# Residue subtractions of the split weights moved from VectorE to GpSimd, and the convolution's steps regrouped

### What is the reference?

```python
xn = rmsnorm(h, norm_mix[i])
proj = xn @ w_in[i]
q, k, v, f_logit, conv_in, g_attn, g_conv = jnp.split(proj, list(split_at), axis=-1)
log_f = jax.nn.log_sigmoid((f_logit + b_forget[i]).astype(jnp.float32))
attn = fox_attention(q..., k..., v..., log_f)          # 8 heads of 64, causal, blocks of 128 queries
branch_a = attn @ w_attn_out[i]
branch_c = conformer_conv(conv_in, conv_w[i], ...)     # GLU, conv of 31 taps, LayerNorm, SiLU, matmul
merged = jax.nn.sigmoid(g_attn) * branch_a + jax.nn.sigmoid(g_conv) * branch_c
h = h + merged @ w_o[i]
h = h + moe_ffn(rmsnorm(h, norm_ffn[i]), ...)          # top 4 of 32 experts
```

### Which lines change?

The residues of blocks 1 and 2 stay on VectorE (`V_LOW = 2`); those of blocks 3 to 17 are computed by GpSimd. Of the four halves of the branch weights' residues, GpSimd computes the first half of each matrix and VectorE the second. Each engine has a semaphore of its own for them (`w_low_v`, `w_low_p`, `out_low_v`, `out_low_p`). On VectorE all 31 taps of channel groups 0 and 1 (62 steps) come right behind the first GLU and ahead of the forget gate's steps; the second GLU and 15 taps of groups 2 and 3 (30 steps) follow ahead of the first softmax, and the other 16 taps (32 steps) go into units 0 to 3, eight steps each.

```diff
--- before.py
+++ after.py
@@ -115,11 +115,11 @@
             buf = w_parts_b[:, 0, part, :] if n % 3 == 2 else w_parts_a[:, n % 3, part, :]
             return buf.rearrange("p (k c) -> p k c", k=KD)
 
-        def low_part(dve, n):
-
-            dve.wait_ge(s["w_high"], n)
-            nc.vector.tensor_tensor(w_part(n, 1), ring_low[:, n % FRONT, :].rearrange("p (k c) -> p k c", k=KD),
-                                    w_part(n, 0), ALU.subtract).then_inc(s["w_low"], 1)
+        def low_part(eng, ops, n, done):
+
+            eng.wait_ge(s["w_high"], n)
+            ops.tensor_tensor(w_part(n, 1), ring_low[:, n % FRONT, :].rearrange("p (k c) -> p k c", k=KD), w_part(n, 0),
+                              ALU.subtract).then_inc(s[done], 1)
 
         conv_parts = x_parts_r[:, :, 0:KA, :]
 
@@ -130,11 +130,11 @@
             first = OUT_HIGH[m] if part == 0 else OUT_SLOT[m]
             return ring_parts[:, first:first + 2, :].rearrange("p s (k n) -> p (s k) n", n=D)
 
-        def out_low(dve, m, half):
-
-            dve.wait_ge(s["out_high"], 2 * m + half + 1)
-            nc.vector.tensor_tensor(ring_parts[:, OUT_SLOT[m] + half, :], ring_low[:, OUT_SLOT[m] + half, :],
-                                    ring_parts[:, OUT_HIGH[m] + half, :], ALU.subtract).then_inc(s["out_low"], 1)
+        def out_low(eng, ops, m, half, done):
+
+            eng.wait_ge(s["out_high"], 2 * m + half + 1)
+            ops.tensor_tensor(ring_parts[:, OUT_SLOT[m] + half, :], ring_low[:, OUT_SLOT[m] + half, :],
+                              ring_parts[:, OUT_HIGH[m] + half, :], ALU.subtract).then_inc(s[done], 1)
 
         def gate_part(c, part):
 
@@ -147,12 +147,16 @@
             ops.tensor_tensor(gate_part(c, 1)[:, cols], ring_low[:, c, cols], gate_part(c, 0)[:, cols],
                               ALU.subtract).then_inc(s[done], 1)
 
+        V_LOW = 2
+
         def wait_low(eng, n):
 
             if n == 0:
                 eng.wait_ge(s["block_done"], 1)
+            elif n <= V_LOW:
+                eng.wait_ge(s["w_low_v"], n)
             else:
-                eng.wait_ge(s["w_low"], n)
+                eng.wait_ge(s["w_low_p"], n - V_LOW)
 
         w_o_sb = view(wide, 0, 8192, "p (k n) -> p k n", k=KD)
         x_parts = wide[:, 0:3072].bitcast(BF16).rearrange("p (t s d) -> p t s d", t=NT, s=3)
@@ -274,7 +278,7 @@
         chunk_dma = [sem(f"chunk_dma{n}") for n in range(RING)]
         pgate_dma = [sem(f"pgate_dma{n}") for n in range(PLE_CHUNKS)]
 
-        names = """attn_high out_high out_low silu_out conv_high pg_high pg_low_p pg_low_v x_high x_low w_high w_low consts params_turned params_ready sumsq mean_sq rstd normed x_turned hnT_ready
+        names = """attn_high out_high out_low_p out_low_v silu_out conv_high pg_high pg_low_p pg_low_v x_high x_low w_high w_low_v w_low_p consts params_turned params_ready sumsq mean_sq rstd normed x_turned hnT_ready
             block_done block_out forget_done f_neg f_exp f_ln f_steps cum_steps cum_q_ready z_ready
             conv_step head_scored scores_done row_max probs_exp probs_norm rows_recip probs_turned probsT_ready pv_done attn_ready
             conv_turned ln_step ln_pow ln_ready ln_back silu_arg silu_ready gates_sig
@@ -621,7 +625,11 @@
             const(nc.gpsimd.memset(reg_f[:, 0:512], 0.0))
             assert n[0] == N_CONST, n[0]
 
+            for n in range(V_LOW + 1, NB):
+                low_part(pool, nc.gpsimd, n, "w_low_p")
             power("ln_step", 4, stat[:, 28:30], stat[:, 26:28], "ln_pow")
+            for m in range(2):
+                out_low(pool, nc.gpsimd, m, 0, "out_low_p")
             power_rows(1)
             pool.wait_ge(s["part_a"], 2 * NT - 1)
             nc.gpsimd.tensor_tensor(rows_ffn[1], rows_ffn[1], x_parts[:, 1, 0, :],
@@ -783,7 +791,7 @@
                 for m in range(KD):
                     for k in range(KA):
                         if m == 0:
-                            pe.wait_ge(s["out_low"], 2 * mat + k // 2 + 1)
+                            pe.wait_ge(s["out_low_p" if k < 2 else "out_low_v"], mat + 1)
                             pe.wait_ge(s[ready], counts[k])
                         for q, (wp, xp) in enumerate(((0, 0), (0, 1), (1, 0))):
                             last = nc.tensor.matmul(bank[first_bank + m // 2][:, (m % 2) * T:(m % 2 + 1) * T],
@@ -1247,8 +1255,9 @@
                 rows = slice(half * 4, half * 4 + 4)
                 nc.vector.tensor_tensor(x_parts_r[:, 1, rows, :], hnT[:, rows, :], x_parts_r[:, 0, rows, :],
                                         ALU.subtract).then_inc(s["x_low"], 1)
-            for n in range(1, 4):
-                low_part(dve, n)
+            for n in range(1, V_LOW + 1):
+                low_part(dve, nc.vector, n, "w_low_v")
+
 
             dve.wait_ge(s["consts"], N_CONST)
             nc.vector.memset(cum_base[0:H, :], 1.0).then_inc(s["cum_steps"], 1)
@@ -1261,27 +1270,23 @@
                 nc.vector.tensor_tensor(z, z, glu_sig, ALU.mult).then_inc(s["z_ready"], 1)
                 dve.wait_ge(s["z_ready"], b + 1)
 
-            def convolve(first, count):
-
-                for n in range(first, min(first + count, 4 * TAPS)):
-                    b, j, m = n // (2 * TAPS), n % (2 * TAPS) // 2, 2 * (n // (2 * TAPS)) + n % 2
-                    if n == 2 * TAPS:
-                        glu(1)
-                    if j:
-                        dve.wait_ge(s["conv_step"], n - 1)
-                        ins = nc.vector.scalar_tensor_tensor(out=conv[:, m, :], in0=z_pad[:, m, j:j + T],
-                                                             scalar=tap(j, m), in1=conv[:, m, :], op0=ALU.mult,
-                                                             op1=ALU.add)
-                    else:
-                        ins = nc.vector.tensor_scalar(conv[:, m, :], z_pad[:, m, 0:T], tap(0, m), cb[:, m:m + 1],
-                                                      ALU.mult, ALU.add)
-                    ins.then_inc(s["conv_step"], 1)
-
-            LATER = 10
+            def convolve(b, taps):
+
+                for j in taps:
+                    for m in (2 * b, 2 * b + 1):
+                        n = 2 * TAPS * b + 2 * j + m % 2
+                        if j:
+                            dve.wait_ge(s["conv_step"], n - 1)
+                            ins = nc.vector.scalar_tensor_tensor(out=conv[:, m, :], in0=z_pad[:, m, j:j + T],
+                                                                 scalar=tap(j, m), in1=conv[:, m, :], op0=ALU.mult,
+                                                                 op1=ALU.add)
+                        else:
+                            ins = nc.vector.tensor_scalar(conv[:, m, :], z_pad[:, m, 0:T], tap(0, m), cb[:, m:m + 1],
+                                                          ALU.mult, ALU.add)
+                        ins.then_inc(s["conv_step"], 1)
+
             glu(0)
-            for n in (4, 5, 6):
-                low_part(dve, n)
-                convolve((n - 4) * LATER, LATER)
+            convolve(0, range(TAPS))
 
             dve.wait_ge(s["forget_done"], 1)
             nc.vector.tensor_scalar(f_tmp[:, 0, :], bank[2][0:H, 0:T], b_f[:, 0:1], None,
@@ -1290,9 +1295,6 @@
             nc.vector.tensor_scalar(f_tmp[:, 1, :], f_tmp[:, 0, :], 0.0, None, ALU.min).then_inc(s["f_steps"], 1)
             nc.vector.scalar_tensor_tensor(out=f_tmp[:, 2, :], in0=f_tmp[:, 0, :], scalar=-1.0, in1=f_tmp[:, 0, :],
                                            op0=ALU.mult, op1=ALU.max).then_inc(s["f_steps"], 1)
-            for n in (7, 8, 9):
-                low_part(dve, n)
-                convolve((n - 4) * LATER, LATER)
             dve.wait_ge(s["f_ln"], 1)
             nc.vector.tensor_tensor(f_tmp[:, 5, :], f_tmp[:, 1, :], f_tmp[:, 4, :],
                                     ALU.subtract).then_inc(s["f_steps"], 1)
@@ -1319,10 +1321,9 @@
             spread(0)
             spread(1)
 
-            for n in (10, 11, 12):
-                low_part(dve, n)
-                convolve(6 * LATER + (n - 10) * 8, 8)
-            TAPS_FIRST, TAPS_UNIT = 6 * LATER + 3 * 8, 7
+            TAPS_FIRST, TAPS_UNIT = 15, 4
+            glu(1)
+            convolve(1, range(TAPS_FIRST))
 
             def softmax(u):
                 b, hp, qb = u % 2, u // 2, u % 2
@@ -1343,6 +1344,8 @@
                     last = nc.vector.tensor_scalar(probs[:, b, hh, 0:nk], probs[:, b, hh, 0:nk],
                                                    sm_stat[:, b, hh:hh + 1], None, ALU.mult)
                 last.then_inc(s["probs_norm"], 1)
+                if u == 6:
+                    out_low(dve, nc.vector, 0, 1, "out_low_v")
                 if u:
                     take_attention(dve, u - 1)
 
@@ -1368,11 +1371,7 @@
 
             for u in range(8):
                 softmax(u)
-                if FIRST_GATE + 3 + u < NB:
-                    low_part(dve, FIRST_GATE + 3 + u)
-                if u >= 6:
```

(6 more changed lines are left out.)

### What does the profiler show before the change?

How to read it: one execution, slowest core, us unless ns; L and a number is a source line. 1 busy time by engine, 2 the same in 40 slices (tenths; PEclk the granted TensorE clock), 3 DMA queues, 4 the chain that set the end, 5 groups by cost and what they waited for, 6 DMA issues and landing times.

```text
span 1211.7 us, 16189 instructions
## 1 busy us (share of the span) xinstructions
PE 1092.6 (90%) x6806; PEld 521.2 (43%) x6806; DVE 318.7 (26%) x603; ACT 190.6 (16%) x350; POOL 27.3 (2%) x40
## 2 busy tenths in 40 slices
PE   7998879999999988888888888888888888888987
PEld 6986768533333333333333333333333333333336
DVE  4895648431111111111111111111111111111136
ACT  4443242220010100000000000100000000000032
POOL 2000000100000000000000000000000000000031
PEclk8997989999999999999999999999999999999998
DMA  9941057769999999999999999999999999999960
GB/s 295 301 142 71 1 183 268 293 249 425 426 429 427 429 427 429 428 429 427 430 427 430 427 431 426 431 427 430 427 431 427 429 429 428 428 428 426 428 256 35
DMA packets 52674, 439.66 MB, mean 363 GB/s; under 512 B 5004, under 2 KB 23972, under 8 KB 27557
## 3 DMA queue, kind: packets, MB, share of 16 engines
q1 hardware_dynamic: 52356, 438.19, 87.1%
q10 hardware_dynamic: 288, 1.05, 0.2%
HBM read 438.17 MB, written 1.05 MB: 362 GB/s over the span
## 4 chain that ended last, share of the span: by engine, by line
DMA 53%; PE 35%; DVE 8%; ACT 2%; issue 2%; SPq 0%; POOL 0%; POOLq 0%; ACTq 0%; DVEq 0%
DMA ring_low<-in_w_up 53%; PE bank L349 16%; PE bank L370 4%; PE bank L690 4%; DVE reg_d L1272 3%; PE bank L809 2%; PE bank L789 2%; DVE w_parts_a L121 1%; PE bank L316 1%; PE bank L380 1%; PE bank L956 1%; DVE w_parts_b L121 1%; DMA reg_c<-in_conv_w 1%; ACT w_parts_a L1008 0%; PE bank L720 0%
## 5 line engine op out<-in xcount | busy, mean ns | idle before, releaser
L349 PE MATMUL bank<-ring_low,wide 128*64 128x512 f32 x2016 | 455.5, 596 | 58.0 <-DMA ring_low<-in_w_up 54.9
L349 PEld LDWEIGHTS bank<-ring_low,wide 128*64 128x64 f32 x2016 | 137.8, 136 | 356.6 <-issue 235.8
L370 PE MATMUL bank<-ring_high,wide 128*64 128x512 f32 x1024 | 226.8, 595 | 21.3 <-ACT wide L438 21.3
L415 DVE TENSOR_SCALAR wide<-bank 128x512 f32<-128x512 f32 x32 | 22.1, 692 | 462.4 <-PE bank L349 462.4
L370 PEld LDWEIGHTS bank<-ring_high,wide 128*64 128x64 f32 x1024 | 70.7, 137 | 155.9 <-issue 127.9
L419 DVE TENSOR_SCALAR wide<-bank 128x512 f32<-128x512 f32 x32 | 22.1, 692 | 226.0 <-PE bank L349 226.0
L432 ACT ACTIVATE wide<-bank 128x256 f32<-128x256 bf16 x32 | 12.3, 384 | 356.6 <-PE bank L326 356.6
L316 PEld LDWEIGHTS bank<-sel,wide 128*128 128x128 bf16 x1536 | 53.8, 118 | 24.7 <-issue 24.7
L380 PE MATMUL bank<-wide 64*128 64x512 f32 x256 | 63.9, 616 | 0.0
L690 PE MATMUL bank<-x_parts_r,w_parts_a 128*128 128x256 f32 x480 | 62.6, 292 | 0.0
L690 PEld LDWEIGHTS bank<-x_parts_r,w_parts_a 128*128 128x128 f32 x480 | 61.0, 200 | 1.3 <-issue 1.3
(11 more groups left out here) (232 smaller groups left out, 726.6 us busy)
## 6 DMA issues: line engine op xcount, KB each, us to landing
ring_high<-in_w_down SPq DMA_DIRECT2D x64, 2048.0 KB, 21.8
ring_low<-in_w_up SPq DMA_DIRECT2D x64, 2048.0 KB, 25.6
ring_low<-in_w_gate SPq DMA_DIRECT2D x62, 2048.0 KB, 24.4
ring_low<-in_w_in SPq DMA_DIRECT2D x18, 1024.0 KB, 10.2
wide<-in_w_o SPq DMA_DIRECT2D x2, 2048.0 KB, 7.6
ring_low<-in_w_ple_gate SPq DMA_DIRECT2D x4, 1024.0 KB, 17.7
ring_low<-in_w_attn_out SPq DMA_DIRECT2D x1, 2048.0 KB, 7.8
ring_low<-in_w_conv_out SPq DMA_DIRECT2D x1, 2048.0 KB, 7.5
```

The lines of the kernel that those rows point to most:

```text
L349: last = nc.tensor.matmul(dst[n * 64:(n + 1) * 64, :], xT[:, GROUP * c + kk, :], at[:, col + n * HALF:col + (n + 1) * HALF], start=False, ...
L370: last = nc.tensor.matmul(bank_y[n * 64:(n + 1) * 64, :], hT[:, k % 4, (k // 4) * 64:(k // 4 + 1) * 64], ring_slot(slot)[:, kk * D + n * H ...
L415: nc.vector.tensor_scalar(g_clip, bank_g[:, :], SWIGLU_LIMIT, None, ALU.min).then_inc(s["gclip_ready"], 1)
```

### How fast was the old version?

| | |
|---|---|
| time, median of 3 runs | 1211.93 us (1209.3 to 1213.83) |
| the profiled execution's own time | 1213.83 us |
| its span | 1211.7 us |
| TensorE busy | 1092.6 us (90%) |
| VectorE busy | 318.7 us (26%) |
| ScalarE busy | 190.6 us (16%) |
| GpSimd busy | 27.3 us (2%) |

### Did it help?

Slower: a run takes 1.7% more time than it did.

The changed kernel takes 1232.24 us (median of 4 runs, 1230.41 to 1233.03) against 1211.84 us (median of 4 runs) before: the ratio is 1.0171, with a 95% interval of 1.0149 to 1.0192. It is slower by 20.4 us. The profiled spans differ by as much (1211.7 and 1232.3 us).

A forecast was written before the change was run, and what follows sets the result against it. VectorE was taken to set the pace from about 54 us, held by GpSimd's subtractions: +24 us at the first softmax turn, +4 and -6 us behind it, +22 us in all, so 1233 us, range 1214 to 1244.

The forecast's parts named there:

- That VectorE sets the pace: Before the experts, from about 54 us: VectorE sets the pace; TensorE's first turn of probabilities starts after 4.91 us idle behind it.
- That the two engines do not overlap: GpSimd subtractions beside VectorE's two-input convolution steps: the steps should wait for GpSimd's whole instruction, as a tiny scan did.
- That moved work costs more than it frees: Residues moved to GpSimd: each costs VectorE up to 4.6 us instead of 2.3.
- The sum: Whole kernel: +24 us at the first softmax turn, +4 and -6 us in what follows, +22 us in all.
- Two steps on the way: Ahead of the first softmax: 62 convolution steps end near 79 us, block 8 starts near 85; next 30 blocked until about 106.
- The second wrong step: Ahead of the first softmax: residues 9 to 12 block 30 convolution steps until about 106 us; first turn near 118.
- the forecast 24: First softmax turn on TensorE: near 118 us instead of 94.18, 24 us late.
- The way to the other side: Convolution steps slip past GpSimd: units fall from 12.2 to about 10 us, first turn 5 us earlier, about 1192 us; faster 0.10.

### Why was the prediction right, and the steps in it that were wrong?

**The main cause.** The kernel is 20.4 us slower (ratio 1.0171) because GpSimd's reads of SBUF and VectorE's work there take turns for whole instructions, and VectorE sets the pace in this stage. With 15 residues of the split weights moved, a convolution step on VectorE takes 693 ns in the mean instead of 480. When GpSimd only filled the same buffers, 3.7 us for each residue and without reading, a step took 481 ns and the kernel 1192.98 us. When the kernel before got ten subtractions on GpSimd that nobody reads, it took 1246.09 us. The new order of the convolution is not the cause: with the order put back and the residues on GpSimd the kernel took 1232.0 us, and with the order alone 1209.27 us, against 1212.89 us for the kernel before beside these runs.

**That VectorE sets the pace** held. Before, TensorE idled 4.91 us ahead of the first turn of probabilities, waiting for VectorE; after, 12.80 us. The chain of waits after lies on VectorE from 30.9 to 78.4 us and, but for about 1.2 us, from 80.6 to 115.4 us.

**That the two engines do not overlap** was read from a scan of 0.28 us that took 2.17 us beside a GpSimd subtraction of 2.13 us. It held on convolution steps wherever a subtraction got its turn among them. The timeline after, in unit 2:

```profile
128.94 7.58 DVE L1280 SCALAR_TENSOR_TENSOR reg_d<-reg_d,params 128x256 f32<-128x256 f32 x8
130.58 4.87 POOL L121 TENSOR_TENSOR w_parts_b<-ring_low,w_parts_b 128x2048 fp32r<-128x2048 f32 x1 [7.57 <-ACT w_parts_b L1016]
```

Eight steps alone take 3.25 us; these took 7.58, longer by 4.33 us, about one subtraction. The Trainium skill, in "SBUF — State Buffer", section "Who interferes with whom", states it as a rule: a VectorE instruction with two SBUF inputs contends with a GpSimd instruction that reads SBUF and not with one that only writes, and one-input forms in a two-port mode contend with either. The fills agree with the first half, with convolution steps at 481 ns. As to the second, one-input operations on 128x2 were held by a fill for up to 1.70 us; in which mode they ran the trace does not show.

**That moved work costs more than it frees** held: 4.67 us on GpSimd for what took 2.29 us on VectorE. "GPSIMD Engine Reference" of the Trainium skill, section "Engine selection", puts two-input elementwise work on VectorE, with GpSimd about 2 times slower; the trace agrees.

**The sum.** It was forecast as 24 us at the first turn, 4 us for three units, less 6 us later: 22 us. Measured: 21.3 us at the first turn, of which 0.5 us is regained until unit 2; 2.2, 2.3 and 0.3 us in units 2, 3 and 4, together 4.8; 5.5 us given back in unit 5, which no longer waits for the convolution's last steps (2.68 us of idle before its turn, before the change); and 0.4 us lost in units 6 and 7, where 1 to 2 us of gain had been forecast.

**Two steps on the way were wrong, and errors offset.** GpSimd was taken to get each subtraction in at once, so that the first 62 convolution steps would end near 79 us and projection block 8 start near 85. GpSimd did so for three blocks. The fourth subtraction, ready at 53.74 us, stood behind VectorE's unbroken run of steps until 69 us, while some 38 steps passed (15.3 us at 0.405). So the steps ended at 69.1 us, 10 us earlier than forecast. Then the forget gate's two small steps took 8.9 us where they had taken 0.7, and block 8 started at 81.11 us. TensorE waited 10.91 us for the late residue, a wait the forecast did not name. That wait did not delay block 8, for ScalarE emptied the bank of results that block 8 writes only at 80.44 us, in 0.57 us, behind the gate. The Trainium skill, in "SBUF — State Buffer", section "Who interferes with whom", has it that whoever issues first holds the port for its whole instruction and the other waits; here GpSimd's subtraction, ready first, waited for 15.3 us of steps that began after it, and the measurement decides.

The second wrong step: the subtractions of blocks 9 to 12 were to hold the next 30 convolution steps until about 106 us, and the first turn was put at 118, with no work named for the 12 us between. They held what stands ahead of those steps. The four small operations that spread the gate's result, the second GLU and the first tap took 19.9 us where they had taken 2.6. The 28 steps behind them took 11.16 us, 0.40 each, and were not held at all. They ended at 113.3 us, 7 us later than forecast, and the turn followed 2.2 us behind. That 21.3 us came so near to the forecast 24 is therefore in part luck.

**The idle lowered the clock, without cost here.** After TensorE had stood idle from 62.7 us, its granted clock was 0.50 and 0.61 of full speed from 69.0 to 78.3 us, near the lower of its two levels (1.2 of 2.4 GHz), and the block that started at 73.66 us took 7.58 us, not 5.92. At the full clock it would have ended 1.7 us earlier, but block 8 could not start before 81.0 us, when its bank was free. The windows after, for the convolution's line (VectorE busy, clock, DMA share, GB/s):

```profile
53.70:69.00 15.30, 15.30 (x40) 0.94 0.02 6
69.00:73.60 4.60, 0.16 (x1) 0.50 0.00 0
73.60:78.30 4.70, 0.00 (x0) 0.61 0.74 223
```

The first line also shows the run of steps that kept GpSimd waiting: VectorE is busy with them without a gap for 15.3 us.

**The way to the other side**, 1192 us if the steps slipped past GpSimd, did not come about with subtractions. It is what the kernel took once GpSimd's work read nothing: 1192.98 us, with the first turn 5.7 us earlier than before and about 10 us for a unit. The relief of VectorE was reckoned rightly, and the exclusion took it away.

### What carries over to other kernels?

An idle GpSimd is no free engine for elementwise work beside a busy VectorE: price a moved instruction at GpSimd's duration, added to VectorE's chain, wherever VectorE works from SBUF to SBUF at that time. This is an upper bound: 15 residues at 2.3 us more each would be 34 us, and the kernel lost 20.4. Look in the trace for a tiny VectorE instruction that lasts as long as a GpSimd one; one such pair told here that the two engines exclude each other. Short steps that others wait for suffer most, for each can be held a whole GpSimd instruction: here 0.28 us became 4.07.

### What was not expected of the hardware?

- Who gets its turn is uneven. Six subtractions on GpSimd that came in a run of convolution steps got in within 0.4 us (4.66 to 4.90 us where 4.57 is the shortest), and one waited 15.3 us. With the old order another one waited 12.2 us. Each of these two waits ended with the run of steps. Why those two lost again and again stays open; it was not tried.
- A fill on GpSimd, which reads nothing, holds one-input operations of VectorE (128x2 in 1.70 us instead of 0.17), while it leaves the two-input steps alone (481 ns).
- A reduction of VectorE that reads PSUM is not held: at 118.59 us it took 0.69 us, as elsewhere, while a GpSimd subtraction ran from 118.44 to 123.0 us.
